# Hybrid attention and PEER block on 8 cores: where the early weights wait in SBUF, when the x rows are squared, and which engine issues three bias tables

## The chip, the cores and the metric

The kernel runs on the 8 cores of one Trainium2 chip, each core with its own copy of the inputs and its own 128 of the 1024 tokens. There is no communication between cores. The metric is the device time of the slowest core in microseconds, over one launch.

## The reference

```
xn   = rms_norm(x, norm_mix_g)                 # 1024 x 1024
proj = xn @ w_in                               # q,k,v of two attentions, and 2048 gate columns
ya   = sliding_window_sink_attention(...) @ w_up_a     # 8 heads of 64, window of 128, chunks of 64
yb   = differential_attention(...) @ w_up_b            # 4 heads, two maps each, over all earlier tokens
x    = x + (gate0 * ya + gate1 * yb) @ w_out
xn2  = rms_norm(x, norm_ffn_g)
q    = xn2 @ peer_wq                           # 8 heads, each scored against 2 x 128 keys
pick 16 of 128*128 experts for each token and head by the sum of two key scores
out  = rms_norm(x + sum over the 128 picks of gelu(xn2 . u[e]) * softmax share * v[e])
```

All of it is in float32. The keys and values of the differential attention are needed for all 1024 tokens, so each core projects them itself; queries, gates and all that follows are for its own 128 tokens.

## The kernel before

**Stages.** The first third (the "front", up to about 260 us) is projections, attention and the query for the experts. TensorE does each sensitive product in three passes of float32r: high part by high, high by low, low by high. So each weight chunk (1024 x 256, 1 MB, 32 in all besides the halved first one) is loaded to a raw buffer `w_raw`, ScalarE (ACT) copies its high part to `w_hi`, and VectorE (DVE) subtracts to get `w_lo`. This is the step ("split", n) on ACT and DVE. The rest (the "back") gathers one pair of expert rows for each token and pick, 128 indirect transfers of 1 MB, issued by GpSimd; DVE takes the dot product, ACT makes a scaled diagonal, TensorE adds.

**What sets the order.** `FRONT` is a list of steps written out by hand. PE, ACT and DVE each walk it and issue their share of each step, so each engine runs in the order of this list and waits by semaphores. SyncE (SP) has an order of its own, written out in its block: it issues every load, and where a buffer is still in use it waits, with all later loads behind it.

**Chunks.** They are numbered: 0 is V0, 1 to 4 the four query chunks, 5 the keys and values of the window attention ("SW"), 6 is V1, 7 and 8 the keys of the differential attention, 9 to 16 the gates, then U, O and W. `LATE` is 9. Before, chunk n below 9 goes to raw buffer n % 3, so chunk 3 needs the first buffer back, chunk 4 the second, chunk 5 the third.

**x.** It comes twice: transposed (`xg`, "x_gained", 8 tiles of 512 KB, multiplied by the gain, split to `xT`), and as rows (`x_raw`, 8 tiles of 512 KB) for the sum of squares on ACT (step "square"). "rstd" 0 needs squares 0 and 1, "rstd" 1 all eight. After "rstd" 1 come the scaling of v, the diagonals, the split of chunk 7, the masked window scores on DVE, their exponentials on ACT ("swa_softmax"), and the transposes of these on PE ("swa_turn", 0). `S["x_lo"]` counts the transposed tiles that are done.

**The bias tables.** `diff_tab` is one buffer of 512 KB, filled four times, once for each head of the differential attention. DVE reads it in ("scores", h) (L1073), and the table of the next head may be written when `S["masked"]` reaches h + 1. Before, SP issues all four, those of heads 1 to 3 by `load_table` among its weight loads.

Of the kernel before, what the change touches and what calls it, by code (L numbers as in the profile page):

```python
# [21 lines left out]
P = 128  # L22
D = 1024
T = 1024
KT = D // P
SLOTS = T // P
WC = 256
# [3 lines left out]
SWA_HEADS, DIFF_HEADS = 8, 4  # L31
# [15 lines left out]
LATE = NUMBER["G", 0]  # L47
SPLIT = [n for n, (kind, _) in enumerate(CHUNKS) if kind not in "UW"]
SPLIT_KB = [64, 80, 96, 8]
RAW_KB = [128, 136, 144, 24, 32, 40, 48, 112, 120, 80]  # L50
EARLY_RAW = 3
LATE_RAW = [0, 1, 2, 3, 0, 1, 4, 5, 6, 2, 3, 0, 1, 4, 5, 6, 7, 8, 2, 3, 0, 1, 4, 9]
# [18 lines left out]
def raw_slot(n):  # L71
    if n < LATE:
        return n % EARLY_RAW
    return LATE_RAW[n - LATE]

# [23 lines left out]
for _s in range(SLOTS):  # L99
# [8 lines left out]
    ("query", 0), ("split", 3), ("query", 1), ("query_out", 0), ("split", 4), ("square", 2), ("query", 2),  # L108
    ("query_out", 1), ("split", 5), ("query_out", 2), ("turn_q", 0), ("query", 3), ("turn_q", 1), ("square", 3),
    ("split", 6), ("swa_kv", 0), ("turn_q", 2), ("query_out", 3), ("square", 4), ("swa_kv", 1), ("square", 5),  # L110
    ("turn_q", 3), ("swa_kv_out",), ("lambda", 0), ("square", 6), ("square", 7), ("rstd", 1),
# [75 lines left out]
def build_program(nc):  # L187
# [20 lines left out]
    def at(name, kb, shape, dtype=F32):  # L208
        return nc.alloc_sbuf_tensor_at(name, shape, dtype, offset=16512 + int(kb * 1024))
# [11 lines left out]
    x_raw = [at(f"x_raw{s}", kb, [P, D]) for s, kb in enumerate((152, 156, 160, 164, 176, 203, 168, 152))]  # L221
    xg = [at(f"x_gained{s}", kb, [P, KT, P]) for s, kb in enumerate((203, 168, 172, 176, 180, 184, 188, 104))]
# [107 lines left out]
    with nc.Block() as block:  # L330
        @block.sync
        def _(eng):
# [17 lines left out]
            eng.dma_start(raw[0][:, :half, :], weights[0][:, :half, :]).then_inc(S["first_in"], 16)  # L350
            load_xT(1)
            eng.dma_start(raw[0][:, half:, :], weights[0][:, half:, :]).then_inc(w_in[0], 16)
            for s in range(2, SLOTS):
                load_xT(s)
            load(1)
            load_x(0)
            load_x(1)
            load(2)
# [5 lines left out]
            eng.dma_start(g_sub[:, :], subln_g.partition_broadcast(P)).then_inc(S["small_in"], 16)  # L364
            eng.wait_ge(S["x_lo"], SLOTS)
            load_x(2)
            load(4)
            load(5)
            load_x(3)
            load_x(4)  # L370
            load(6)
            for s in range(5, SLOTS):
                if s == SLOTS - 1:
                    eng.wait_ge(S["sumsq"], 1)
                load_x(s)
            eng.dma_start(swa_tab[:, :, :], swa_bias).then_inc(S["swa_tab_in"], 16)
            eng.dma_start(diff_tab[:, :], diff_bias[0]).then_inc(S["diff_tab_in"], 16)
            load(7)
# [3 lines left out]
            for n in range(8, LATE + EARLY_RAW):  # L382
# [3 lines left out]
            def load_table(h):  # L386
                eng.wait_ge(S["masked"], h)
                eng.dma_start(diff_tab[:, :], diff_bias[h]).then_inc(S["diff_tab_in"], 16)

            load_table(1)  # L390
            load_table(2)

            eng.wait_ge(S["k_sum"], NEAR_USED)
            for n in range(LATE + EARLY_RAW, LATE + 6):
                load(n)
# [3 lines left out]
            load_table(3)  # L399
# [340 lines left out]
        def _(eng):  # L740
# [6 lines left out]
            for step, *a in FRONT + BACK:  # L747
# [22 lines left out]
                elif step in ("split", "split_high"):  # L770
                    n = a[0]
                    eng.wait_ge(w_in[raw_slot(n)], raw_loads(n))
                    if before_split(n) is not None:
                        used_wait(eng, S, before_split(n))
                    elif n == NUMBER["G", 1]:
                        eng.wait_ge(S["k_sum"], NEAR_USED)
                    elif n == 2:
                        eng.wait_ge(S["x_lo"], SLOTS)
# [458 lines left out]
def weight_chunks(w_in, w_up_a, w_up_b, w_out, peer_wq):  # L1237

    swa_q = [QA + h * HD + d for j in range(4) for h in (j, 4 + j) for d in range(HD)]
    up = np.concatenate([w_up_a, w_up_b], axis=0)  # L1240
    columns = {"V": (w_in, VB), "G": (w_in, GL), "K": (w_in, KB), "U": (up, 0), "O": (w_out, 0), "W": (peer_wq, 0),
               "SW": (w_in, KA)}
    chunks = []
    for kind, c in CHUNKS:
        if kind == "Q":
            cols = (swa_q + list(range(QB, QB + 512)))[c * WC:(c + 1) * WC]
            m = w_in[:, cols]
        else:
# [36 lines left out]
```

## Time and profile before

| | us |
|---|---|
| median of 3 timed runs | 640.38 |
| range of the runs | 639.81 to 643.8 |
| profiled execution: span of the slowest core (core 6) | 642.4 |
| profiled execution: spans of the 8 cores | 627.1 to 642.4 |

For the profiled execution no time besides its spans is given. Its span is 2.0 us above the median and lies within the range of the runs. The time is that of the slowest core, so a change counts as far as it moves the last of the eight. Core 6 is the core shown where no other is named.

### The profile page before, as it was taken

What the parts mean: (1) busy time and instruction counts of PE and PEld (TensorE: products, weight loads), DVE (VectorE), ACT (ScalarE), POOL (GpSimd) and SP (SyncE); (2) the same over time, 40 slices, a digit from 0 to 9 for tenths busy, and PEclk for the clock granted to TensorE, in tenths of its full rate; (3) what the DMA queues carried; (4) which work ended last, traced back from release to release, by engine and by line L of the source; (5) the groups of instructions that cost most, each with busy time, mean ns of one, the idle gap of its engine ahead of it and who ended that gap; (6) DMA issues with size and microseconds to landing.
All of it is one profiled execution on the core that took longest, in us unless ns stands there. A gap on an engine that the chain in (4) does not pass through costs nothing.

```text
span 642.4 us, 5989 instructions; the slowest of 8 cores (627.1 to 642.4 us)
## 1 busy us (share of the span) xinstructions
PE 514.6 (80%) x2122; PEld 333.8 (52%) x2122; DVE 349.0 (54%) x812; ACT 195.7 (30%) x392; POOL 122.4 (19%) x133
## 2 busy tenths in 40 slices
PE   1998999999799998698667775777577667868795
PEld 1998898788798988543223332233222222323331
DVE  3944303467756575896655565565555564333444
ACT  3546852245553322332031021121121122110123
POOL 0000000000000051154232333234224222322300
PEclk9887999999888897799787878878989787887899
DMA  8999172046997859999999999999999999999994
GB/s 235 324 231 326 48 263 99 34 147 203 312 365 219 326 181 327 365 305 329 347 342 338 332 326 336 340 339 333 336 331 337 332 335 337 340 335 331 336 338 175
DMA packets 28398, 185.23 MB, mean 288 GB/s; under 512 B 3536, under 2 KB 3920, under 8 KB 7632
## 3 DMA queue, kind: packets, MB, share of 16 engines
q0 software_dynamic: 18576, 134.23, 61.7%
q1 hardware_dynamic: 9792, 50.61, 24.2%
q8 instruction: 17, 0.28, 0.2%
q14 instruction: 13, 0.11, 0.1%
HBM read 184.30 MB, written 0.52 MB: 288 GB/s over the span
## 4 chain that ended last, share of the span: by engine, by line
DMA 44%; PE 42%; DVE 8%; issue 3%; ACT 3%; SPq 0%; POOL 0%; DVEq 0%; POOLq 0%; ACTq 0%
DMA expert_rows<-experts,expert 39%; PE banks L732 14%; PE banks L182 6%; PE banks L184 6%; PE banks L183 6%; PE banks L487 5%; DMA w_raw<-weights 4%; DVE expert_rows L1206 3%; PE banks L467 2%; DVE w_lo L937 2%; PE banks L459 1%; DMA diff_tab<-diff_bias 1%; DVE x_gained L991 1%; ACT w_hi L742 1%; DVE xT L937 1%
## 5 line engine op out<-in xcount | busy, mean ns | idle before, releaser
L732 PE MATMUL banks<-expert_rows,diag 128*128 128x512 f32 x512 | 273.4, 695 | 98.2 <-ACT diag L912 98.2
L732 PEld LDWEIGHTS banks<-expert_rows,diag 128*128 128x128 f32 x512 | 111.3, 224 | 259.7 <-issue 134.0
L1206 DVE CUSTOM_DVE_ANT_0 expert_rows<-expert_rows,banks 128x1024 f32<-128x1024 f32 x128 | 155.4, 1219 | 155.4 <-DMA expert_rows<-experts,expert 155.1
L442 POOL DMA_INDIRECT expert_rows<-experts,expert x127 | 120.3, 948 | 485.5 <-PE banks L732 229.4
L182 PE MATMUL banks<-w_hi,xT 128*128 128x256 f32 x240 | 74.1, 309 | 17.9 <-DVE w_lo L937 15.7
L906 ACT ACTIVATE act<-hidden,rstd_sb 128x4 f32<-128x4 f32 (+2 forms) x39 | 11.5, 296 | 226.6 <-DVE hidden L1206 226.6
L937 DVE TENSOR_TENSOR w_lo<-w_raw,w_hi 128x2048 fp32r<-128x2048 f32 (+1 forms) x22 | 48.3, 2193 | 51.3 <-ACT w_hi L742 51.3
L183 PE MATMUL banks<-w_lo,xT 128*128 128x256 f32 x240 | 71.9, 300 | 0.0
L184 PE MATMUL banks<-w_hi,xT 128*128 128x256 f32 x240 | 71.8, 299 | 0.0
L912 ACT ACTIVATE diag<-ident_sb,act_w 128x128 f32<-128x128 f32 x128 | 41.9, 391 | 69.8 <-DVE act_w L1211 68.1
L182 PEld LDWEIGHTS banks<-w_hi,xT 128*128 128x128 f32 x240 | 50.5, 210 | 19.4 <-issue 13.8
L183 PEld LDWEIGHTS banks<-w_lo,xT 128*128 128x128 f32 x240 | 50.7, 211 | 0.2 <-issue 0.2
L184 PEld LDWEIGHTS banks<-w_hi,xT 128*128 128x128 f32 x240 | 50.6, 211 | 0.0
L742 ACT ACTIVATE w_hi<-w_raw 128x2048 fp32r<-128x2048 f32 (+1 forms) x22 | 40.0, 1827 | 15.2 <-DMA w_raw<-weights 10.5
L487 PE MATMUL banks<-xn2T,w_raw 128*128 128x128 f32 x256 | 34.9, 298 | 1.7 <-issue 1.6
L487 PEld LDWEIGHTS banks<-xn2T,w_raw 128*128 128x128 f32 x256 | 33.7, 214 | 2.4 <-issue 2.4
L182 PE MATMUL banks<-xT,w_hi 128*128 128x512 f32 x64 | 25.6, 400 | 0.0
L184 PE MATMUL banks<-xT,w_lo 128*128 128x512 f32 x64 | 25.0, 391 | 0.0
L183 PE MATMUL banks<-xT,w_hi 128*128 128x512 f32 x64 | 24.9, 390 | 0.0
L467 PE MATMUL banks<-w_raw,oT 128*128 128x256 f32 x64 | 15.9, 409 | 0.0
L467 PEld LDWEIGHTS banks<-w_raw,oT 128*128 128x128 f32 x64 | 13.0, 207 | 1.9
L1073 DVE CUSTOM_DVE_ANT_0 scores_diff<-banks,diff_tab 128x1024 f32<-128x1024 f32 x8 | 9.5, 1221 | 7.6 <-PE banks L184 3.8
(188 smaller groups left out, 447.7 us busy)
## 6 DMA issues: line engine op xcount, KB each, us to landing
w_raw<-weights SPq DMA_DIRECT2D x32, 1024.0 KB, 10.8
x_gained<-x_turned SPq DMA_DIRECT2D x8, 512.0 KB, 12.5
x_raw<-x_rows SPq DMA_DIRECT2D x8, 512.0 KB, 14.5
diff_tab<-diff_bias SPq DMA_DIRECT2D x4, 512.0 KB, 7.7
expert_rows<-experts,expert POOLq DMA_INDIRECT x127, 27.4
w_raw<-weights SPq DMA_DIRECT2D x2, 512.0 KB, 9.9
swa_tab<-swa_bias SPq DMA_DIRECT2D x1, 1024.0 KB, 17.1
gate_bias_sb<-gate_bias SPq DMA_DIRECT2D x1, 1024.0 KB, 6.4
```

What stands on the lines that cost most here:

```text
L182: nc.tensor.matmul(out, ah, bh, start=first, stop=False)
L183: nc.tensor.matmul(out, ah, bl, start=False, stop=False)
L184: return nc.tensor.matmul(out, al, bh, start=False, stop=last)
L442: eng.indirect_dma_start(rows[j % ROWS][:, :], None, experts, bass.IndirectOffsetOnAxis(expert[:, j:j + 1], 0)).then_inc(row_in[j % ROWS], 16)
L467: last = nc.tensor.matmul(to, left[:, k, :], raw[raw_slot(n)][:, k, :], start=start and k == k0, stop=stop and k == k1 - 1)
L487: last = nc.tensor.matmul(to, raw[raw_slot(n)][:, k, i * P:(i + 1) * P], x2T[:, k, :], start=k == 0, stop=k == KT - 1)
L732: last = nc.tensor.matmul(bank[:, 2 + b, :], diag[j % DIAGS][:, :], rows[j % ROWS][:, D + b * 512:D + (b + 1) * 512], start=False, stop=j ...
L742: nc.scalar.activation(dst, src, ACT.Copy, scale=scale).then_inc(S[name], 1)
L906: nc.scalar.activation(act[:, g], hidden[:, g], ACT.Gelu, scale=rs[:, 12:13]).then_inc(S["gelued"], 1)
L912: nc.scalar.activation(diag[j % DIAGS][:, :], ident, ACT.Copy, scale=act_w[:, j:j + 1]).then_inc(S["diag_made"], 1)
L937: nc.vector.tensor_tensor(dst, src, f32(hi), ALU.subtract).then_inc(S[name], 1)
L1206: nc.vector.tensor_tensor_reduce(out=u, in0=u, in1=x_ps, scale=1.0, scalar=0.0, op0=ALU.mult, op1=ALU.add, accum_out=hidden[:, j:j + 1]).t ...
```

## The change

Four things, all in the front:

1. **Raw buffers.** Two are added, at 152 and 160 KB (numbers 10 and 11). Chunk 3 goes to the first of them and chunk 4 to the second, chunk 5 to the first of all. Eight late assignments are renamed to match. The x tiles that lay there move. SP issues chunk 2 ahead of x rows 0 and 1, chunk 5 ahead of the wait for the transposed tiles, chunk 4 first behind it, then x rows 2 and 3, chunk 6, x rows 4 to 7, chunk 7. The window table now waits for six squares, the first differential table for eight.
2. **The first chunk.** Its two halves lie one after the other in DRAM, and both are issued ahead of transposed tile 1.
3. **Squares.** In `FRONT`, squares 2 to 5 move behind the query chunks.
4. **Tables 1 to 3.** ACT issues the table of head h + 1 in ("softmax", h), between the wait for `masked` and the exponentials.

```
-RAW_KB = [128, 136, 144, 24, 32, 40, 48, 112, 120, 80]
-EARLY_RAW = 3
+RAW_KB = [128, 136, 144, 24, 32, 40, 48, 112, 120, 80, 152, 160]
+EARLY_RAW = [0, 1, 2, 10, 11, 0, 1, 2, 0]
...
     if n < LATE:
-        return n % EARLY_RAW
+        return EARLY_RAW[n]
...
-            eng.dma_start(raw[0][:, :half, :], weights[0][:, :half, :]).then_inc(S["first_in"], 16)
-            load_xT(1)
-            eng.dma_start(raw[0][:, half:, :], weights[0][:, half:, :]).then_inc(w_in[0], 16)
+            eng.dma_start(raw[0][:, :half, :], halves[0]).then_inc(S["first_in"], 16)
+            eng.dma_start(raw[0][:, half:, :], halves[1]).then_inc(w_in[0], 16)
...
             load(1)
+            load(2)
             load_x(0)
             load_x(1)
-            load(2)
             load(3)
...
+            load(5)
             eng.wait_ge(S["x_lo"], SLOTS)
+            load(4)
             load_x(2)
-            load(4)
-            load(5)
             load_x(3)
-            load_x(4)
             load(6)
...
+            load(7)
+            eng.wait_ge(S["sumsq"], 6)
             eng.dma_start(swa_tab[:, :, :], swa_bias).then_inc(S["swa_tab_in"], 16)
+            eng.wait_ge(S["sumsq"], SLOTS)
             eng.dma_start(diff_tab[:, :], diff_bias[0]).then_inc(S["diff_tab_in"], 16)
-            load(7)
...
-            load_table(1)
-            load_table(2)
...
-            load_table(3)
...
                     eng.wait_ge(S["masked"], h + 1)
+                    if h + 1 < DIFF_HEADS:
+                        eng.dma_start(diff_tab[:, :], diff_bias[h + 1]).then_inc(S["diff_tab_in"], 16)
```

SP, the loads from chunk 2 on (`w_raw_65`, `66`, `67`, `75`, `76` are raw buffers 0, 1, 2, 10 and 11; `x_raw_75` to `82` before are the x rows 0 to 7, `77` to `84` in the changed program). Before:

```order
L339 DMA w_raw_67<-weights 128x2048
L339 DMA w_raw_65<-weights 128x2048 [waits w_lo]
L360 DMA ident_sb<-ident 128x128
...
L364 DMA subln_gain<-diff_subln_g 128x128
L342 DMA x_raw_77<-x_rows 128x1024 [waits x_lo]
L339 DMA w_raw_66<-weights 128x2048 [waits w_lo]
L339 DMA w_raw_67<-weights 128x2048 [waits w_lo]
L342 DMA x_raw_78<-x_rows 128x1024
L342 DMA x_raw_79<-x_rows 128x1024
L339 DMA w_raw_65<-weights 128x2048 [waits w_lo]
```

The same place in the changed program:

```order
L339 DMA w_raw_75<-weights 128x2048
L360 DMA ident_sb<-ident 128x128
...
L364 DMA subln_gain<-diff_subln_g 128x128
L339 DMA w_raw_65<-weights 128x2048 [waits w_lo]
L339 DMA w_raw_76<-weights 128x2048 [waits x_lo]
L342 DMA x_raw_79<-x_rows 128x1024
L342 DMA x_raw_80<-x_rows 128x1024
L339 DMA w_raw_66<-weights 128x2048 [waits w_lo]
L342 DMA x_raw_81<-x_rows 128x1024
```

Chunk 3 (`w_raw_65` before, `w_raw_75` now) has lost its wait; chunk 5 (`w_raw_67` before, `w_raw_65` now) stands ahead of chunk 4 (`w_raw_66` before, `w_raw_76` now), and x row 2, which stood ahead of both, behind them.

ACT, from the split of chunk 5 on. Before:

```order
L742 ACTIVATE qT<-banks 128x256 [waits q_turned] x2
L763 ACTIVATE squares,sumsq_sb<-x_raw_78 128x1024 [waits sumsq,x_in3]
L742 ACTIVATE w_hi_50<-w_raw_65 128x2048 [waits q_sum,w_in0]
L742 ACTIVATE qT<-banks 128x256 [waits q_turned]
L742 ACTIVATE q_rows<-banks,rstd_sb 128x256 [waits q_sum]
L763 ACTIVATE squares,sumsq_sb<-x_raw_79 128x1024 [waits sumsq,x_in4]
L763 ACTIVATE squares,sumsq_sb<-x_raw_80 128x1024 [waits sumsq,x_in5]
L742 ACTIVATE qT<-banks 128x256 [waits q_turned]
L742 ACTIVATE k_rows<-banks,rstd_sb 128x128 [waits lam_sum,swa_kv_sum]
```

The same place in the changed program:

```order
L733 ACTIVATE w_hi_50<-w_raw_66 128x2048 [waits q_sum,w_in1]
L733 ACTIVATE qT<-banks 128x256 [waits q_turned]
L733 ACTIVATE q_rows<-banks,rstd_sb 128x256 [waits q_sum]
L754 ACTIVATE squares,sumsq_sb<-x_raw_79 128x1024 [waits sumsq,x_in2]
L754 ACTIVATE squares,sumsq_sb<-x_raw_80 128x1024 [waits sumsq,x_in3]
L733 ACTIVATE qT<-banks 128x256 [waits q_turned]
L754 ACTIVATE squares,sumsq_sb<-x_raw_81 128x1024 [waits sumsq,x_in4]
L754 ACTIVATE squares,sumsq_sb<-x_raw_82 128x1024 [waits sumsq,x_in5]
L733 ACTIVATE k_rows<-banks,rstd_sb 128x128 [waits lam_sum,swa_kv_sum]
```

Behind the last copy to `qT`, four squares are left now (4, 5, and further down 6 and 7), where two were.

ACT around ("softmax", 2). Before:

```order
L742 ACTIVATE kT_hi_59<-kT_scaled_63 128x512 [waits k_scaled]
L833 ACTIVATE scores_diff_93,sum_d<-scores_diff_93,negmax_d 128x1024 [waits masked]
L833 ACTIVATE scores_diff_93,sum_d<-scores_diff_93,negmax_d 128x1024
L742 ACTIVATE w_hi_50<-w_raw_67 128x2048 [waits k_sum,w_in2]
L742 ACTIVATE w_hi_51<-w_raw_68 128x2048 [waits gate_sum,w_in3]
```

The same place in the changed program:

```order
L733 ACTIVATE kT_hi_59<-kT_scaled_63 128x512 [waits k_scaled]
L822 DMA diff_tab<-diff_bias 128x1024 [waits masked]
L824 ACTIVATE scores_diff_95,sum_d<-scores_diff_95,negmax_d 128x1024 x2
L733 ACTIVATE w_hi_50<-w_raw_65 128x2048 [waits k_sum,w_in0]
L733 ACTIVATE w_hi_51<-w_raw_68 128x2048 [waits gate_sum,w_in3]
```

The table's issue stands between the wait and the exponentials, and it has left SP's list, where it stood behind three chunk loads.

## Rows read from the trace of the kernel before

**Rows 1.** Spans of the cores, with the mean granted TensorE clock.

```profile
core 4: 642.0 us, clock 0.888
core 5: 638.1 us, clock 0.890
core 6: 642.4 us, clock 0.885
```

**Rows 2.** The page, part 4: the chain that ended last, share of the span by engine.

```profile
DMA 44%; PE 42%; DVE 8%; issue 3%; ACT 3%; SPq 0%; POOL 0%; DVEq 0%; POOLq 0%; ACTq 0%
```

**Rows 3.** Timelines: first gather of core 6, then core 5 (start, duration, engine, work, idle before).

```profile
228.66 1.07 POOL L442 DMA_INDIRECT expert_rows<-experts,expert  x1 [228.21 <-DVE expert L944]
...
220.15 1.07 POOL L442 DMA_INDIRECT expert_rows<-experts,expert  x1 [219.70 <-DVE expert L944]
```

**Rows 4.** Timeline of PE, core 6: the longest idle times ahead of 170 us.

```profile
51.72 0.58 PE L182 MATMUL banks<-w_hi,xT 128*128 128x256 f32 x1 [2.52 <-DVE w_lo L937]
...
157.26 0.44 PE L459 MATMUL banks<-ident_sb,scores_diff 128*128 128x128 f32 x2 [0.57 <-DVE scores_diff L1088]
...
166.71 0.63 PE L459 MATMUL banks<-ident_sb,o 128*128 128x128 f32 x4 [0.82 <-DVE negmax_d L1078]
...
169.29 0.35 PE L182 MATMUL banks<-w_hi,xT 128*128 128x256 f32 x1 [1.96 <-DVE gates L1105]
```

**Rows 5.** Timeline of ACT, core 6: the first half-chunk, and chunk 4.

```profile
10.41 1.06 ACT L742 ACTIVATE w_hi<-w_raw 128x1024 fp32r<-128x1024 f32 x1 [3.45 <-DMA w_raw<-weights]
...
47.43 1.92 ACT L742 ACTIVATE w_hi<-w_raw 128x2048 fp32r<-128x2048 f32 x1 [3.90 <-DMA w_raw<-weights]
```

**Rows 6.** Timelines: query chunk 3 on PE of core 4, chunk 4 on ACT of core 5.

```profile
50.76 0.42 PE L182 MATMUL banks<-w_hi,xT 128*128 128x256 f32 x1 [3.10 <-DVE w_lo L937]
...
44.17 1.92 ACT L742 ACTIVATE w_hi<-w_raw 128x2048 fp32r<-128x2048 f32 x1
```

**Rows 7.** Stretches of core 6: length, granted clock, DMA share, GB/s.

```profile
34.00:36.00 2.00, 0.81 0.91 107
...
38.00:40.00 2.00, 0.81 0.72 130
...
44.00:46.00 2.00, 1.00 1.04 332
```

**Rows 8.** Stretches of cores 6, 6 and 4: busy time (instructions) of each engine, clock, DMA.

```profile
51.00:57.80 6.80, 6.08 (x28) 6.08 (x29) 2.96 (x2) 2.30 (x4) 0.00 (x0) 0.50 1.00 348
170.40:173.80 3.40, 3.40 (x18) 3.40 (x17) 3.38 (x4) 2.65 (x3) 0.00 (x0) 0.50 0.98 323
...
50.80:57.00 6.20, 6.20 (x46) 6.20 (x47) 2.29 (x1) 3.87 (x7) 0.00 (x0) 0.81 0.97 330
```

**Rows 9.** Timelines of ACT, DVE and PE, core 6: from the squares to the window transposes.

```profile
61.88 1.06 ACT L763 ACTIVATE squares<-x_raw 128x1024 f32<-128x1024 f32 x1
...
64.47 0.38 ACT L742 ACTIVATE qT<-banks 128x256 f32<-128x256 f32 x1 [0.20 <-PE banks L459]
...
75.32 2.29 DVE L937 TENSOR_TENSOR w_lo<-w_raw,w_hi 128x2048 fp32r<-128x2048 f32 x1 [6.40 <-ACT w_hi L742]
...
85.22 0.19 ACT L824 ACTIVATE sink_term<-sink_term 128x8 f32<-128x8 f32 x1
...
86.54 0.60 PE L459 MATMUL banks<-ident_sb,scores_swa 128*128 128x128 f32 x4
```

**Rows 10.** Timeline of SP, core 6, and how long table 3 took to land.

```profile
148.43 1.28 SPq L339 DMA_DIRECT2D w_raw<-weights  x3
153.05 0.33 SPq L388 DMA_DIRECT2D diff_tab<-diff_bias  x1
...
DMA to landing us min/median/max: 10.8/10.8/10.8
```

**Rows 11.** Timelines of DVE: the scores of head 3 on core 6, then core 4.

```profile
163.98 1.22 DVE L1073 CUSTOM_DVE_ANT_0 scores_diff<-banks,diff_tab 128x1024 f32<-128x1024 f32 x1 [3.76 <-issue]
...
162.07 1.22 DVE L1073 CUSTOM_DVE_ANT_0 scores_diff<-banks,diff_tab 128x1024 f32<-128x1024 f32 x1 [3.24 <-issue]
```

More of the change, by code:

```diff
@@ L49 @@
 SPLIT_KB = [64, 80, 96, 8]
-RAW_KB = [128, 136, 144, 24, 32, 40, 48, 112, 120, 80]
-EARLY_RAW = 3
-LATE_RAW = [0, 1, 2, 3, 0, 1, 4, 5, 6, 2, 3, 0, 1, 4, 5, 6, 7, 8, 2, 3, 0, 1, 4, 9]
+RAW_KB = [128, 136, 144, 24, 32, 40, 48, 112, 120, 80, 152, 160]
+EARLY_RAW = [0, 1, 2, 10, 11, 0, 1, 2, 0]
+LATE_RAW = [1, 2, 0, 3, 1, 2, 4, 5, 6, 0, 3, 1, 2, 4, 5, 6, 7, 8, 0, 3, 1, 2, 4, 9]
 KEYS = [(0, 0), (0, 1), (1, 0), (1, 1), (2, 0), (3, 0), (2, 1), (3, 1)]
@@ L107 @@
 FRONT += [
[L108 to L111, printed above, removed]
+    ("query", 0), ("split", 3), ("query", 1), ("query_out", 0), ("split", 4), ("query", 2), ("query_out", 1),
+    ("split", 5), ("turn_q", 0), ("query_out", 2), ("query", 3), ("turn_q", 1), ("split", 6), ("swa_kv", 0),
+    ("turn_q", 2), ("query_out", 3), ("square", 2), ("swa_kv", 1), ("square", 3), ("turn_q", 3), ("square", 4),
+    ("square", 5), ("swa_kv_out",), ("lambda", 0), ("square", 6), ("square", 7), ("rstd", 1),
     ("value", 1, 0), ("turn_k",), ("value_out", 1), ("value_out", 2), ("value_out", 3), ("diagonals",), ("split", 7),
@@ L220, in build_program @@
     raw = [at(f"w_raw{s}", kb, [P, KT, WC]) for s, kb in enumerate(RAW_KB)]
-    x_raw = [at(f"x_raw{s}", kb, [P, D]) for s, kb in enumerate((152, 156, 160, 164, 176, 203, 168, 152))]
-    xg = [at(f"x_gained{s}", kb, [P, KT, P]) for s, kb in enumerate((203, 168, 172, 176, 180, 184, 188, 104))]
+    x_raw = [at(f"x_raw{s}", kb, [P, D]) for s, kb in enumerate((192, 199, 168, 176, 180, 184, 203, 188))]
+    xg = [at(f"x_gained{s}", kb, [P, KT, P]) for s, kb in enumerate((203, 168, 172, 176, 180, 184, 188, 164))]
     squares = at("squares", 124, [P, D])
@@ L349, in _ @@
             half = KT // 2
-            eng.dma_start(raw[0][:, :half, :], weights[0][:, :half, :]).then_inc(S["first_in"], 16)
-            load_xT(1)
-            eng.dma_start(raw[0][:, half:, :], weights[0][:, half:, :]).then_inc(w_in[0], 16)
-            for s in range(2, SLOTS):
+            halves = weights[0].rearrange("p k c -> (p k c)").rearrange("(h p k c) -> h p k c", h=2, p=P, k=half)
+            eng.dma_start(raw[0][:, :half, :], halves[0]).then_inc(S["first_in"], 16)
+            eng.dma_start(raw[0][:, half:, :], halves[1]).then_inc(w_in[0], 16)
+            for s in range(1, SLOTS):
                 load_xT(s)
             load(1)
+            load(2)
             load_x(0)
             load_x(1)
-            load(2)
             load(3)
@@ L364, in _ @@
             eng.dma_start(g_sub[:, :], subln_g.partition_broadcast(P)).then_inc(S["small_in"], 16)
+            load(5)
             eng.wait_ge(S["x_lo"], SLOTS)
+            load(4)
             load_x(2)
-            load(4)
-            load(5)
             load_x(3)
-            load_x(4)
             load(6)
-            for s in range(5, SLOTS):
-                if s == SLOTS - 1:
-                    eng.wait_ge(S["sumsq"], 1)
+            for s in range(4, SLOTS):
                 load_x(s)
+            load(7)
+            eng.wait_ge(S["sumsq"], 6)
             eng.dma_start(swa_tab[:, :, :], swa_bias).then_inc(S["swa_tab_in"], 16)
+            eng.wait_ge(S["sumsq"], SLOTS)
             eng.dma_start(diff_tab[:, :], diff_bias[0]).then_inc(S["diff_tab_in"], 16)
-            load(7)
             eng.wait_ge(S["swa_masked"], 1)
             eng.dma_start(bias[:, :], gate_bias.partition_broadcast(P)).then_inc(S["gate_bias_in"], 16)
-            for n in range(8, LATE + EARLY_RAW):
+            for n in range(8, LATE + 3):
                 load(n)
@@ L385, in _ @@
             eng.dma_start(gain_final[:, :], gains["norm_final_g"].partition_broadcast(P)).then_inc(S["gain_final_in"], 16)
-            def load_table(h):
-                eng.wait_ge(S["masked"], h)
-                eng.dma_start(diff_tab[:, :], diff_bias[h]).then_inc(S["diff_tab_in"], 16)
-            load_table(1)
-            load_table(2)
             eng.wait_ge(S["k_sum"], NEAR_USED)
-            for n in range(LATE + EARLY_RAW, LATE + 6):
+            for n in range(LATE + 3, LATE + 6):
                 load(n)
@@ L776, in _ @@
                         eng.wait_ge(S["k_sum"], NEAR_USED)
-                    elif n == 2:
-                        eng.wait_ge(S["x_lo"], SLOTS)
                     copy(wh[split_slot(n)][:, :, :], raw[raw_slot(n)][:, :, :], "w_hi")
@@ L1251, in weight_chunks @@
         chunks.append(m.reshape(KT, P, WC).transpose(1, 0, 2))
+    chunks[0] = chunks[0].reshape(P, 2, KT // 2, WC).transpose(1, 0, 2, 3).reshape(P, KT, WC)
     return np.ascontiguousarray(np.stack(chunks))
```

## The prediction

> **What bounds the kernel now.** I looked at the spans first [rows 1]: the two slowest cores are 6 and 4, 0.4 us apart, and core 5, a quick one of the same die, is 4.3 us ahead of core 6. The time can't fall by more than that unless core 5 gains too. Then the chain that ended last [rows 2]: it is transfers and TensorE. The transfers are the gathers of the back, which the change doesn't touch. They begin at 228.66 us on core 6 and at 220.15 on core 5 [rows 3], so the back takes 413.7 and 418.0 us, whatever the front did. What the front of a core gains, its end gains, so the question is what PE waits for ahead of its first gather. On core 6 it is little [rows 4]: 2.52 us for the low part of chunk 4 at 51.72, 0.57 at 157.26, 0.82 for the masked scores of head 3 at 166.71, and 1.96 at 169.29 for a gate that DVE does behind these scores. All else of this stretch is TensorE at work.
>
> Idle time costs more than itself. From 51.0 to 57.8 and from 170.4 to 173.8 core 6 was granted 0.50 of the clock, the 1.2 GHz level, and both stretches lie behind such an idle time [rows 4, 8]. In the first, 28 matmuls took 6.08 us, 0.217 each; on core 4 46 took 6.20, 0.135 each: 28 times the difference is 2.3 us lost. In the second, 18 took 3.40: 1.0 us lost. Yet core 4 waited 3.10 us at the same place and kept 0.81 [rows 6, 8], so a long wait doesn't always bring it.
>
> **Table 3 (a gain).** SP issues it at 153.05, behind three chunk loads of 148.43, and it lands 10.8 us later, at 163.9 [rows 10]. DVE has stood idle for 3.76 us when it starts the scores at 163.98, on core 4 for 3.24 [rows 11]. That is the landing of the table: no other input of these scores comes so late, and the row's "issue" says only that no semaphore of an engine ended the wait. Issued by ACT, the table goes out at about the same instant, since both wait for `masked`, but not behind what SP has queued. What it needs is between 1.6 us of pure transfer (512 KB at 332 GB/s [rows 7]) and the 10.8 of now. If it shares the engines half and half with the chunk loads that is 3.2 us, with about 2 for the start, so it lands near 158.3. DVE is free at 160.2 (163.98 less 3.76). So the whole wait goes: 3.8 us on core 6, 3.2 on core 4. PE's side says the same: 0.82 + 1.96 + 1.0 of slow clock is 3.8. Next in line is DVE's own work, which is in front of the scores today. The chunks of SP that share the engines come 1.6 us later; the gates that use them lie behind these scores and move up by 3.8, and the change issues the next chunk behind no table, so I cost this at nothing; uncovered it would be 1.6.
>
> The first thing that the row shows is a table that waits in a queue while DVE idles. The Trainium skill, "DMA: Bandwidth & Descriptors", section "Issuing engines are not separate DMA queues", says that transfers issued by any engine run on the same 16 engines and interleave, so another issuer brings no bandwidth. Taken as "no gain" this term would be 0; but the same page, section "Queues, rings and completion order", has each engine take turns between the queues, packet by packet, which lets a late small transfer of another queue pass. No row of this trace has loads from SP and ACT together, so the first reading is a rival below.
>
> **ACT's issue (a cost).** ACT now issues before each of three exponentials. ACT issued no transfer before. The nearest row is SP's issue of the same table, 0.33 us [rows 10]; three in a row took 1.28, 0.43 each. Between 0 and 0.6; I take 0.4. Two are hidden by PE's queue of keys; at head 2 PE does wait for the result, 0.57 us at 157.26 [rows 4], and this grows by 0.4. Net for the tables: 3.4 us gained on core 6, 2.8 on core 4. Tables 1 and 2 were early and stay so.
>
> **Chunk 4 (a cost, or a gain).** It lands at 47.4; ACT and DVE need 4.3 us more, and PE starts at 51.72 [rows 4, 5]. It gets a buffer of its own, so SP issues it some 4 us earlier. But the queue was then full up to 47 us: what counts is what is ahead. That was x row 2; now it is chunk 5. 512 KB more at 332 GB/s is 1.6 us later. Against it stands that the queue was not well used: from 34 to 40 us it moved 107 to 130 GB/s, at shares from 0.91 down to 0.72 [rows 7]. Chunk 5 will stand there to be moved. The unused share alone, 0.09 of 2 us and 0.28 of 4, is 1.3 us of work. Filled on every engine this leaves 0.3; but a chunk has landed only when the slowest of its 16 parts has, and that engine had less to fill, so I take +0.7. The ends are +1.6, and -2.3 if all of these 6 us ran at 332 GB/s (1.3 MB more, 3.9 us). On core 5 chunk 4 came 3.3 us sooner [rows 5, 6] and PE had no wait, so 0.7 costs it nothing.
>
> **Squares (a cost).** ACT's next copy to `qT` at 64.47 waits for PE [rows 9], so what ACT did ahead of it was covered. Behind it begins a chain without slack: squares, rstd, v, diagonals, split of chunk 7, DVE's low part at 75.32 right behind it, window scores, exponentials. It ends at 85.41, and PE takes the result up at 86.54: 1.1 us to spare. Two squares more, each 1.06 + 0.19 for the read-out of its sum, is 2.5 us. 1.1 is covered, 1.4 becomes a wait. It costs nothing ahead: chunk 6 is split one square earlier, but PE didn't wait for it. Ends: 0 if the chain has slack that I don't see, 2.5 if none is left. The window table, issued behind six squares (about 67 us), may take its 5 us and more: DVE wants it near 80.
>
> **Start.** Both halves of chunk 0 ahead of tile 1, and contiguous. The first half keeps ACT waiting until 10.41 [rows 5]. DVE does tile 1 ahead of the second low part, so the second half gains nothing. A faster first half could bring up to 2 us, but on cores 4 and 6 PE then just waits longer for chunk 4. I take 0. Chunk 2 ahead of x rows 0 and 1 delays the first square by some 3 us; PE has the work of the V chunk then. I take 0.
>
> **The sum.** Core 6: +0.7 + 1.4 - 3.4 = -1.3, so 641.1. Core 4: +0.7 + 1.4 - 2.8 = -0.7, so 641.3. Core 5: +1.4 and no more than a few tenths back, 639.5 or less. The slowest goes from 642.4 to 641.3, 1.1 us less; taken off the median of 640.38, which is 2.0 below this profile, that is **639.3 us**, with its own range of 637.5 to 641.5.
>
> **Rivals.** *Table no sooner:* if the loads of SP hold the engines, the table lands near 163 again, and +0.7 + 1.4 + 0.4 is 2.5 slower than before: 642.9. For: every engine was busy, the share in 170.4:173.8 is 0.98. Against: the transfer itself needs 1.6 us of the 10.8. *Clock (the slower side):* the wait for chunk 4 grows, and core 4, which kept its clock, loses it as core 6 did, 2.3 us. It decides as soon as core 4 is the last core: 641.3 + 2.3 is 1.2 over 642.4, so 641.6; with the upper end of chunk 4, 642.5. For: its wait is already longer than core 6's. Against: at 3.10 us it kept it. *Early loads do help:* chunk 4 comes 2.3 sooner. Core 6 then also keeps its clock, cores 4 and 6 fall below 639, and the last is core 5: 638.1 + 1.4 less what a faster start gives it, 0 to 2. That is 3 to 5 us less than 642.4: 636.5. For: the poor rates from 34 to 40 us. Against: the slowest part decides. *More than that:* squares cost nothing as well, 634 or less.
>
> **How the numbers follow.** Forecast 0.43, table no sooner 0.13, clock 0.14, early loads 0.22, more than that 0.06, and 0.02 for a loss beyond the ends (a chain that I overlook). The range takes in the four first: 635.3 to 643.2. 1% is 6.4 us, about what a measurement of this kernel can tell from no change: under 634.0 I give 0.05, over 646.8 0.02, between them 0.93.
>
> **What would show it.** In the profile after: table 3 lands within 6 us of its issue and DVE starts scores 3 right behind its other work; PE's waits of 0.82 and 1.96 are gone. PE's wait for `w_lo` near 52 us is still there on cores 4 and 6, 2 to 4 us. The window transposes wait about 1.4 us for ACT on all cores, core 5 too. Wrong would be: chunk 4 landing before 46 on core 6, no idle time ahead of the window transposes, or table 3 landing 9 us or more behind its issue.

## The result, and the profile after

Changed, the kernel takes 643.61 us at the median of 6 runs (642.06 to 644.69), against 640.6 of the kernel before beside it (638.6 to 643.8). The ratio is 1.0049, with an interval of 1.0033 to 1.0065: 3 us slower. The forecast was 639.3 with a range up to 643.2, so both sign and range missed, by little, and the interval leaves no doubt of the sign.

The profiled execution of the changed kernel is quicker than that of before shown above, 640.7 us against 642.4, which misleads: cores of before ran long stretches at 0.81 of the clock [rows 7], and no core of after does. A second profile of the kernel before (run 1), taken later and on another chip, has full clock there; on that chip the kernel before takes 640.1 us. Its spans and those of after (core, span, mean clock), first after:

```profile
core 3: 640.7 us, clock 0.906
core 4: 635.4 us, clock 0.915
core 5: 638.3 us, clock 0.896
core 6: 633.3 us, clock 0.904
```

And the kernel before, profiled again:

```profile
core 4: 624.7 us, clock 0.918
core 5: 636.3 us, clock 0.897
core 6: 626.5 us, clock 0.901
```

All comparisons of traces below are with this second profile. Since the cores of one execution differ by up to 12 us, I compare means over the eight cores; each number in this table is such a mean, read from the rows of all cores.

| mean of 8 cores, us | before, again | after | difference |
|---|---|---|---|
| PE's first matmul | 12.4 | 11.0 | -1.5 |
| chunk 4 landed | 44.1 | 45.3 | +1.1 |
| its low part ready (DVE) | 48.5 | 49.5 | +1.0 |
| PE's waits for low parts, 45 to 56 us | 1.9 | 3.1 | +1.2 |
| PE's waits from 58 to 92 us | 0 | 1.1 | +1.1 |
| scores 0 start on DVE | 110.5 | 113.6 | +3.2 |
| table 3 issued | 147.7 | 150.8 | +3.2 |
| from its issue to its landing | 9.6 | 10.7 | +1.1 |
| DVE's idle time ahead of scores 3 | 2.7 | 3.3 | +0.6 |
| PE's waits from 145 to 190 us | 3.3 | 4.2 | +0.9 |
| first gather | 217.7 | 221.6 | +3.9 |
| from there to the end | 414.0 | 415.5 | +1.5 |

Such a mean moves from profile to profile of kernels with the same loads: with SP's old order, chunk 4 landed at 43.6 to 45.5 us in the two profiles of before and those of runs 2, 5 and 8. So the +1.1 of chunk 4 isn't settled by this table, but by runs 6 and 7. The +1.1 of table 3 is: where SP issued it behind three chunks (runs 1, 3, 7, 8, 10) it landed after 9.3 to 9.9 us at the mean and DVE waited 2.2 to 2.8; where ACT issued it (the changed kernel, runs 2, 4, 6, 12), after 10.5 to 10.9, and DVE waited 3.1 to 3.4.

**Table 3** came no sooner. ACT's timeline on core 3, the slowest of after, shows the issue between the wait for `masked` and the exponentials, as planned (start, duration, engine, work, idle before; then, in the view of the tile, how long it took to land):

```profile
153.41 0.34 ACTq L822 DMA_DIRECT2D diff_tab<-diff_bias  x1
153.79 1.15 ACT L824 ACTIVATE scores_diff<-scores_diff,negmax_d 128x1024 f32<-128x1024 f32 x1 [3.63 <-DVE negmax_d L1069]
...
DMA to landing us min/median/max: 11.1/11.1/11.1
```

That answers [rows 10], where SP's took 10.8. Tables 1 and 2, which ACT issued into an empty queue at 122.6 and 131.9, took 3.4 and 3.3. The transfers of core 3, first from 153 to 158 us, then from 158 to 164.6, show why (queue, kind: packets, MB, share of the 16 engines; q1 is SP's, q10 ACT's):

```profile
q1 hardware_dynamic: 196, 1.46, 100.8%
...
DMA packets 350, 1.97 MB, mean 299 GB/s; under 512 B 45, under 2 KB 45, under 8 KB 173
...
q1 hardware_dynamic: 206, 1.45, 79.0%
q10 hardware_dynamic: 144, 0.52, 26.4%
```

ACT's table has a queue of its own, but nothing of it moves for 4.7 us after the issue; its first packet starts at 158.14. Then the two queues take turns. The second line, on the packet sizes, gives the exchange rate: 173 less 45 is 128 packets of the table, of 4 KB each, and 350 less 173 is 177 of SP's, of 8 KB. While both are active, from 158.1 to 163.8, each queue sends 20 to 27 packets per us, so the table gets about one byte in three, not half. On core 3 it landed at 164.5 us: it passed two of the four chunks that SP had issued ahead of it (landed at 156.0, 159.9, 165.2 and 169.8), but not the first two.

The wait for the first packet was 3.4 to 5.5 us on the 24 cores of this profile and those of runs 2 and 4. In it, SP's queue moved 1.2 to 1.5 MB on every one of these cores.

DVE's scores 3 and what PE waits for behind them, answering [rows 11] and the last of [rows 4], core 3:

```profile
164.63 1.23 DVE L1064 CUSTOM_DVE_ANT_0 scores_diff<-banks,diff_tab 128x1024 f32<-128x1024 f32 x1 [3.68 <-issue]
...
158.00 0.66 PE L450 MATMUL banks<-ident_sb,scores_diff 128*128 128x128 f32 x4 [0.95 <-DVE scores_diff L1079]
167.36 0.63 PE L450 MATMUL banks<-ident_sb,o 128*128 128x128 f32 x4 [0.74 <-DVE negmax_d L1069]
169.95 0.35 PE L182 MATMUL banks<-w_hi,xT 128*128 128x256 f32 x1 [1.96 <-DVE gates L1096]
```

The waits of 0.82 and 1.96 are still there as 0.74 and 1.96, and the one at head 2 has grown from 0.57 to 0.95, the 0.4 of ACT's issue.

**Chunk 4 and the start.** ACT's splits of the half-chunks and of chunk 4 on core 6, answering [rows 5], and PE's wait for it on cores 6 and 3, answering [rows 4, 6]:

```profile
8.90 1.06 ACT L733 ACTIVATE w_hi<-w_raw 128x1024 fp32r<-128x1024 f32 x1 [2.23 <-DMA w_raw<-weights]
10.55 1.06 ACT L733 ACTIVATE w_hi<-w_raw 128x1024 fp32r<-128x1024 f32 x1 [0.59 <-DMA w_raw<-weights]
...
44.96 1.91 ACT L733 ACTIVATE w_hi<-w_raw 128x2048 fp32r<-128x2048 f32 x1 [3.64 <-DMA w_raw<-weights]
...
49.25 0.39 PE L182 MATMUL banks<-w_hi,xT 128*128 128x256 f32 x1 [2.55 <-DVE w_lo L928]
...
51.76 0.58 PE L182 MATMUL banks<-w_hi,xT 128*128 128x256 f32 x1 [5.02 <-DVE w_lo L928]
```

With the first half there at 8.9 instead of 10.4, PE starts earlier, by 1.5 us at the mean of the cores. Most of this is gone before query chunk 3, which PE reaches only some 0.4 us earlier (46.5 us at the mean): at 14 to 15 us PE waits 0.3 to 1.1 us for the low part of the second half on every core, 0.5 more at the mean than before. At query chunk 3 now every core waits (0.9 to 5.5 us). Six of eight cores were granted half the clock there, for 3.4 or 6.8 us; in the second profile of before, two. Core 3 (columns as in [rows 8]):

```profile
52.00:57.00 5.00, 5.00 (x28) 5.00 (x29) 1.91 (x1) 0.19 (x2) 0.00 (x0) 0.60 0.97 334
```

**Squares.** PE of core 3, ahead of the transposes of the window attention's keys, and then ahead of a product of the values of the differential attention, next to the window transposes of [rows 9]:

```profile
66.92 0.44 PE L450 MATMUL banks<-ident_sb,k_rows 128*128 128x128 f32 x2 [0.92 <-ACT v_swa L733]
87.27 0.36 PE L182 MATMUL banks<-w_hi,xT 128*128 128x256 f32 x1 [0.15 <-ACT v L775]
```

Both stand on all eight cores, 1.06 to 1.08 together. Neither was there before.

**The half clock** has a price of its own. From the ready low part of chunk 4 to scores 0 took 62.7 us on the two cores of the changed kernel that kept the clock, 64.1 to 64.2 on the three that had half of it for 3.4 us, and 64.5 to 65.3 on the three that had it for 6.8.

### The profile page after: what moved, and what is told of

It is laid out like the page before. It is cut to its first block, busy times and chain, and to the rows that moved or that the text cites. A ratio compares the mean times of both kernels' runs of the same rounds, so it can differ in the third digit from the quotient of the medians.

```text
span 640.7 us, 5988 instructions; the slowest of 8 cores (633.3 to 640.7 us)
## 1 busy us (share of the span) xinstructions
PE 506.9 (79%) x2122; PEld 326.1 (51%) x2122; DVE 349.2 (55%) x812; ACT 195.9 (31%) x392; POOL 122.5 (19%) x133
## 4 chain that ended last, share of the span: by engine, by line
DMA 44%; PE 35%; DVE 9%; ACT 5%; issue 3%; another core or an unknown queue 2%; SPq 0%; POOL 0%; DVEq 0%; ACTq 0%; POOLq 0%
DMA expert_rows<-experts,expert 39%; PE banks L723 14%; PE banks L182 5%; PE banks L184 4%; PE banks L183 4%; PE banks L478 3%; DVE expert_rows L1197 3%; DMA w_raw<-weights 3%; PE banks L458 2%; DMA x_gained<-x_turned 1%; DVE xT L928 1%; DVE x_gained L982 1%; DMA diff_tab<-diff_bias 1%; ACT w_hi L733 1%
## 5 line engine op out<-in xcount | busy, mean ns | idle before, releaser
L182 PE MATMUL banks<-w_hi,xT 128*128 128x256 f32 x240 | 72.2, 301 | 18.5 <-DVE w_lo L928 16.3
L928 DVE TENSOR_TENSOR w_lo<-w_raw,w_hi 128x2048 fp32r<-128x2048 f32 (+1 forms) x22 | 48.1, 2192 | 45.8 <-ACT w_hi L733 45.5
L183 PE MATMUL banks<-w_lo,xT 128*128 128x256 f32 x240 | 70.0, 292 | 0.0
L184 PE MATMUL banks<-w_hi,xT 128*128 128x256 f32 x240 | 70.0, 292 | 0.0
L182 PEld LDWEIGHTS banks<-w_hi,xT 128*128 128x128 f32 x240 | 48.3, 201 | 20.3 <-issue 11.5
L183 PEld LDWEIGHTS banks<-w_lo,xT 128*128 128x128 f32 x240 | 48.4, 202 | 0.2 <-issue 0.2
L184 PEld LDWEIGHTS banks<-w_hi,xT 128*128 128x128 f32 x240 | 48.2, 201 | 0.0
L733 ACT ACTIVATE w_hi<-w_raw 128x2048 fp32r<-128x2048 f32 (+1 forms) x22 | 39.9, 1827 | 10.9 <-DMA w_raw<-weights 7.8
L458 PE MATMUL banks<-w_raw,oT 128*128 128x256 f32 x64 | 14.3, 379 | 0.0
L182 PEld LDWEIGHTS banks<-xT,w_hi 128*128 128x128 f32 x64 | 12.0, 188 | 2.7 <-issue 0.4
```

Source lines behind the costliest of these rows:

```text
L182: nc.tensor.matmul(out, ah, bh, start=first, stop=False)
L183: nc.tensor.matmul(out, ah, bl, start=False, stop=False)
L184: return nc.tensor.matmul(out, al, bh, start=False, stop=last)
L458: last = nc.tensor.matmul(to, left[:, k, :], raw[raw_slot(n)][:, k, :], start=start and k == k0, stop=stop and k == k1 - 1)
L733: nc.scalar.activation(dst, src, ACT.Copy, scale=scale).then_inc(S[name], 1)
L928: nc.vector.tensor_tensor(dst, src, f32(hi), ALU.subtract).then_inc(S[name], 1)
```

## The experiments

All ratios are to the kernel before on the same chip. There were three chips: runs 2, 3, 6 and 9 (kernel before 633.9 us), runs 1, 5, 10 and 11 (640.1), and runs 4, 7, 8 and 12 (640.0). Of these the changed kernel was measured on the third alone. "Core mean" is the mean of all cores' spans over the timed runs.

**1. The kernel before, once more.** No edit.

> The kernel before, unchanged, for a profile on this chip. The profile of before that the prediction rests on had cores at 0.81 of the clock from 22 to 40 us; here I expect full clock there, PE at query chunk 3 about 3 us earlier, and so a wait of PE for chunk 4 on most cores (1 to 4 us) where cores 0, 2 and 5 of that profile had none.

It gave the trace used above. In it seven of eight cores wait near query chunk 3, 0.9 to 4.4 us in all. PE gets there at 46.1 to 48.6 us; in the first profile the cores that waited got there at 47.7 to 49.2, and cores 2 and 5 so late that they didn't wait.

**2. Tables alone.** Before, with ACT's issue of tables 1 to 3 and nothing else:

```
-            load_table(1)
-            load_table(2)
...
-            load_table(3)
...
+                    if h + 1 < DIFF_HEADS:
+                        eng.dma_start(diff_tab[:, :], diff_bias[h + 1]).then_inc(S["diff_tab_in"], 16)
```

> The kernel before, with only part 4 of the change: ACT issues tables 1 to 3. One-line theory (a transfer issued by ACT still stands behind the chunk loads that SP has issued, and now behind four of them): table 3 has its first packet 4 us or more after its issue and lands 10 to 12 us after it on the slow cores, DVE waits 3 to 4 us ahead of the scores of head 3 on all cores, and the time is 1 to 3 us above the kernel before (ratio 1.002 to 1.005). Bypass theory (the one of the prediction; what went wrong lies elsewhere): the table lands within 6 us and the time is 2 to 3.5 us below (0.995).

1.0013 (0.9991 to 1.0034), core mean +1.7 us. Table 3 took 10.7 us at the mean, DVE waited 3.3. Core 5, all three tables:

```profile
L825 ACTq DMA_DIRECT2D diff_tab<-diff_bias x3: 335/335/382, 116.8 to 147.6; - x3
...
DMA to landing us min/median/max: 3.2/3.3/11.1
```

So the late landing is no effect of the other three parts of the change.

**3. The changed kernel, tables by SP.** The reverse edit of run 2, made to the changed kernel, with `load_table(3)` at its old place: behind three gate chunks and ahead of the fourth, number 17.

> The changed kernel with part 4 undone: SP issues the tables where it did before. One-line theory: table 3 stands behind three chunks instead of four, lands 8 to 11 us after its issue, and the time falls 1 to 3 us below the changed kernel's 643.6, to 641 to 642.5. If part 4 does no harm: 643.6 within 0.7. If it brought the gain that was predicted and the rest cost more: 646 or more.

1.0062 (1.0043 to 1.0081). Table 3 landed 9.7 us after its issue at the mean, though strictly behind SP's chunks; DVE waited 2.7. Behind three chunks in SP's queue it comes 1 us sooner than from a queue of its own. In the time no gain shows against the changed kernel's 1.0049 and 1.0074 (run 12), all intervals overlapping.

**4. The changed kernel, one chunk fewer in front of table 3.** Before, three chunks stood ahead of it, in the changed kernel SP has sent a fourth. Here SP holds that one (number 17) until head 2 is masked, which is when ACT issues the table:

```
+            eng.wait_ge(S["masked"], 3)
             for n in range(NUMBER["U", 0], NUMBER["U", 2]):
                 load(n)
```

> The changed kernel, but SP holds chunk 17 back until the scores of head 2 are done, so that table 3, issued by ACT, has three chunk loads ahead of it and not four. One-line theory: its first packet comes 1 to 3 us sooner than 4.7 us behind its issue, it lands 2 to 3 us sooner (8 to 9 us), DVE waits 1 to 2 us less, and the time falls by 0 to 1.5 us below the changed kernel. Theory that the engines merely alternate between the two issuers' packets: first packet and landing as in the changed kernel, since the three chunks already fill all 16 engines.

1.0078 (1.0052 to 1.0104). Landing 10.9 us at the mean, DVE's wait 3.4. On core 3 the first packet of the table starts 5.5 us after the issue (4.7 in the changed kernel), on core 0 4.7 (3.4); at the mean of the cores it is 4.6, against 4.1 in run 12, the changed kernel on the same chip. The queues of the first 5 us, from 150 to 155, the landing, and DVE's scores 3:

```profile
q1 hardware_dynamic: 164, 1.21, 102.1%
...
DMA to landing us min/median/max: 11.5/11.5/11.5
...
161.96 1.23 DVE L1065 CUSTOM_DVE_ANT_0 scores_diff<-banks,diff_tab 128x1024 f32<-128x1024 f32 x1 [4.06 <-issue]
```

So a fourth chunk issued earlier is not what makes the table wait for its first packet. (Chunk 17 isn't absent: it goes out at the same instant as the table, 150.3 us on core 3.) What holds the table back is open; the 1.2 to 1.5 MB that SP's queue moved in between was the same here, with three chunks queued ahead, as with four.

**5. Two table buffers.** The kernel before, with the tables of heads 1 and 3 in a buffer of their own (the place of `gain_final`, which is loaded later), all by SP:

```
+                if h > 1:
+                    eng.wait_ge(S["masked"], h - 1)
+                eng.dma_start(diff_tabs[h % 2][:, :], diff_bias[h]).then_inc(S["diff_tab_odd_in" if h % 2 else "diff_tab_in"], 16)
...
             load_table(2)
+            load_table(3)
...
-            load_table(3)
```

> The kernel before, with two table buffers: the tables of heads 1 and 3 go to the place of the final gain (which is loaded later), so that table 3 is issued by SP right behind the scores of head 1 and not of head 2. If the wait for table 3 is what it seems, it lands by 137 us, the 2 to 4 us that DVE stands idle ahead of the scores of head 3 go on every core, and the time falls by 2 to 3.5 us, ratio 0.9945 to 0.997. If the wait is made up for later: 1.000.

0.9962 (0.9946 to 0.9978), 637.54 us against 640.13: the quickest version of this study. Core 4, issue and landing of table 3, then scores 3 of DVE, now without a wait:

```profile
128.23 0.33 SPq L388 DMA_DIRECT2D diff_tab<-diff_bias  x1
...
DMA to landing us min/median/max: 3.3/3.3/3.3
...
156.75 1.22 DVE L1073 CUSTOM_DVE_ANT_0 scores_diff<-banks,diff_tab 128x1024 f32<-128x1024 f32 x1
```

The prediction's value for this wait was about right (3.8 and 3.2 on its two cores): first gather at 214.6 at the mean, 3.1 us ahead of run 1. But the time fell by 2.6 and the core mean by 1.1. In its profile the back took 419.3 us, against 414.4 to 414.8 of runs 7, 8 and 10. The gathers of core 5 ran at 332 GB/s from 240 to 600 us, first here, then in run 10's kernel:

```profile
240.00:600.00 360.00, 265.38 (x496) 110.22 (x495) 197.72 (x517) 67.24 (x177) 109.62 (x116) 0.81 0.99 332
```

```profile
240.00:600.00 360.00, 257.47 (x522) 109.27 (x521) 200.04 (x522) 67.62 (x178) 109.79 (x116) 0.85 0.99 336
```

Cores 1 to 7 are between 332 and 334 here; in run 10, 335 or 336 on six of the eight. 134 MB at 332 instead of 335 are 3.6 us. Here all first gathers lie within 4.8 us (212.4 to 217.1), in run 1 within 9.4. That is not enough to make the gathers slow: in run 11 the first gathers lie within 5.4 us (212.6 to 218.0), and its cores ran at 333 to 335. The cause is open.

**6. Chunk 4 ahead of chunk 5.** The changed kernel, with two lines of SP exchanged:

```
-            load(5)
             eng.wait_ge(S["x_lo"], SLOTS)
             load(4)
+            load(5)
```

> The changed kernel with chunk 4 issued ahead of chunk 5, both behind the wait for the transposed tiles. Theory that the order of the two decides: chunk 4 lands 3 us earlier, at 41 to 44 us instead of 44 to 47.5, PE's wait ahead of query chunk 3 falls from 2 to 5.5 us to 0 to 2, its clock stays up, and the time falls by 3 to 5 us, to 639 to 641. Rival (the slowest engine of the queue sets the landing, whatever is ahead): chunk 4 still lands after 44 on most cores and the time stays within 1 us of 643.6.

1.0021 (1.0001 to 1.0041). Chunk 4 landed at 41.8 at the mean instead of 45.3, PE's wait fell from 3.1 to 0.9, and one core instead of six was at half clock near 50 us. Core 3, which waited longest of these:

```profile
43.09 1.91 ACT L733 ACTIVATE w_hi<-w_raw 128x2048 fp32r<-128x2048 f32 x1 [3.87 <-DMA w_raw<-weights]
...
47.38 0.38 PE L182 MATMUL banks<-w_hi,xT 128*128 128x256 f32 x1 [2.79 <-DVE w_lo L928]
```

A megabyte in front costs 3.5 us against the changed kernel's profile, and 3.1 against run 3's, which has the changed order and ran on the same chip. At 332 GB/s [rows 7] it is 3.2: the idle share of the queue from 34 to 40 us absorbed none of it. In the time that is about half of the change's loss, if the ratios of different chips may be compared.

**7. The loads' order alone.** The kernel before, with the buffers and SP's order of the changed kernel, but its own first chunk, squares and tables. The diff is that of `RAW_KB`, `EARLY_RAW`, the x tiles and SP's loads shown above.

> The kernel before, with only the new raw buffers, the new places of the x tiles and SP's new order (part 1). Theory that chunk 5 ahead of chunk 4 is the largest cost: chunk 4 lands 1 to 2 us later than before, PE waits 2 to 5 us for it on most cores, and the time is 1.5 to 2.5 us above before (ratio 1.002 to 1.004), the larger part of the changed kernel's 3. If part 1 only costs together with the earlier start of part 2: ratio 1.001 or less.

1.0037 (1.0017 to 1.0058), core mean +2.5. Chunk 4 landed at 47.0, against 45.0 in run 8, which has the old order, on the same chip, and 44.1 in run 1 on another. PE waited 4.1 us, 5.6 on core 6. By its median this is the dearest of the four parts.

**8. Squares alone.** The kernel before with the four squares behind the query chunks:

```
-    ("query", 0), ("split", 3), ("query", 1), ("query_out", 0), ("split", 4), ("square", 2), ("query", 2),
...
+    ("turn_q", 2), ("query_out", 3), ("square", 2), ("swa_kv", 1), ("square", 3), ("turn_q", 3), ("square", 4),
+    ("square", 5), ("swa_kv_out",), ("lambda", 0), ("square", 6), ("square", 7), ("rstd", 1),
```

> The kernel before, with only squares 2 to 5 moved (part 3). Theory: PE waits 0.9 us at the turned keys and some tenths near 84 us on every core, as in the changed kernel, and the time rises by 0.7 to 1.5 us (ratio 1.001 to 1.0025). The forecast's working had 1.4 us. Rival (it is made up for before the gathers): 1.000.

1.0021 (0.9995 to 1.0046), so the time alone doesn't resolve it; core mean +1.3. PE, core 3: the same two waits as in the changed kernel.

```profile
61.21 0.44 PE L459 MATMUL banks<-ident_sb,k_rows 128*128 128x128 f32 x2 [0.98 <-ACT v_swa L742]
81.56 0.36 PE L182 MATMUL banks<-w_hi,xT 128*128 128x256 f32 x1 [0.15 <-ACT v L786]
```

**9. The changed kernel, squares back.** The reverse of run 8's edit.

> The changed kernel with squares 2 to 5 in the order of before. Squares theory: the waits of PE for ACT at the turned keys (0.9 us) and ahead of the window transposes go, scores 0 begin 1 to 2 us earlier against PE's start of query chunk 3, and the time falls by 1 to 2 us to about 642. If the squares are hidden: 643.6. Against it stands that x row 2 now lands behind chunk 4, so that square 2 holds up the split of chunk 5 by up to 2 us: if that reaches PE, nothing is gained.

1.0040 (1.0015 to 1.0065). Both waits are gone on all cores. The time is within the interval of the changed kernel's, so the 1 us isn't resolved here.

**10. The first chunk alone.** The kernel before, with both halves contiguous and ahead of transposed tile 1:

```
-            load_xT(1)
-            eng.dma_start(raw[0][:, half:, :], weights[0][:, half:, :]).then_inc(w_in[0], 16)
-            for s in range(2, SLOTS):
+            eng.dma_start(raw[0][:, half:, :], halves[1]).then_inc(w_in[0], 16)
+            for s in range(1, SLOTS):
```

> The kernel before, with only part 2: the halves of chunk 0 contiguous and both ahead of tile 1. Theory that a head start is given back at chunk 4: PE starts 1.5 to 2.5 us earlier, its wait ahead of query chunk 3 grows by about as much less what the faster start gives the queue, and the time is the same within 1 us. Rival (the whole queue moves up with the first half): chunk 4 lands 1.5 to 2 us earlier too, and the time falls by 1.5 to 2 us, ratio 0.997.

0.9986 (0.9967 to 1.0005), core mean -0.4. PE starts 1.5 us earlier than in run 1 and the first gather comes 0.4 earlier. Chunk 4 lands at 43.6 against 44.1, and PE waits near query chunk 3 for 1.6 us at the mean, against 1.9. So the head start isn't given back in this wait, as expected above: PE reaches the chunk only some 0.4 us earlier. Of the rest, 0.5 us is a longer wait at 14 to 15 us; what takes the remainder is open.

**11. A combination.** The changed kernel with chunk 4 first, squares back, and two table buffers by SP.

> The changed kernel with chunk 4 ahead of chunk 5, the squares in the order of before, and two table buffers issued by SP. If the costs found so far add up (chunk order about 2.5 us, squares about 1, tables from ACT about 1.5, wait for table 3 about 3): 5 to 8 us below the changed kernel, 1 to 4 us below the kernel before, ratio 0.994 to 0.998. If square 2, whose row lands behind chunk 4 and 5, holds up ACT: ratio 1.000 or more.

0.9971 (0.9951 to 0.9992): better than before, not better than run 5. ACT and PE of core 3 show what the parts do to each other:

```profile
47.38 1.06 ACT L762 ACTIVATE squares<-x_raw 128x1024 f32<-128x1024 f32 x1 [2.69 <-DMA x_raw<-x_rows]
...
51.48 0.41 PE L458 MATMUL banks<-ident_sb,q_rows 128*128 128x128 f32 x2 [1.28 <-ACT qT L741]
53.08 0.43 PE L182 MATMUL banks<-w_hi,xT 128*128 128x256 f32 x1 [1.19 <-DVE w_lo L934]
```

The square of x row 2 is back at its early place, but this row is loaded behind chunks 4 and 5 now. ACT stands for it (2.2 to 3.2 us on all eight cores), the queries are turned late, and PE waits 1.28 and 1.19 us. Squares' place and rows' place in the queue go together.

**12. The changed kernel, once more.** No edit.

> The changed kernel on the chip of these runs, for the comparison of the parts: ratio 1.0035 to 1.006 as measured before. PE's waits near 50 us are 2 to 5 us on all cores, 1.07 us near 63 and 84 us, DVE's wait for table 3 is 2.5 to 4.

1.0074 (1.0044 to 1.0104). Its means are those of the first time: PE's waits 3.5 near 50 us and 1.05 from 58 to 92, table 3 10.5 us. Slower by 0.5 to 0.7% on two chips.

**The parts against the whole.** Order +0.37%, squares +0.21%, tables +0.13%, first chunk -0.14% add up to +0.57%. The changed kernel has +0.49% and +0.74%. In core means +2.5, +1.3, +1.7 and -0.4 make 5.1 us, against 4.7 in run 12. The parts alone account for the loss, as far as four intervals of about 0.2% each, 0.4% together, can say.

## Why the prediction was wrong

**Table 3, the failed step.** The term was -3.4 us on core 6 and -2.8 on core 4, with the table landing near 158.3 because it shares the engines "half and half with the chunk loads", "with about 2 for the start". Measured: +0.6 of wait on DVE, +0.9 on PE. Two sizes in it were wrong. The start took 4.7 us on core 3, where an empty queue took 1.1; and the share was about a third in bytes, so that 512 KB took 5.8 us and not 3.2. 4.7 + 5.8 and 0.6 to the completion are the 11.1. SP's own place, behind three chunks but ahead of the fourth, was the better one, by about 1 us in five profiles of each kind. What I had as a rival of 0.13, "table no sooner", is what happened: +0.7 + 1.4 + 0.4 gave 642.9, and the ratio on the median before gives 643.5. That the two are so close is partly luck: this rival counts nothing for the half clock and nothing for a table that lands later than before.

Two rules of the Trainium skill, "DMA: Bandwidth & Descriptors", bear on this. Section "Queues, rings and completion order" lets an engine take turns between queues packet by packet: the trace agrees from 158.1 us on, with the packets' own sizes as the exchange rate, and for the 4.7 us ahead of that it shows no turn at all. Section "Issuing engines are not separate DMA queues" has another issuer save only the time that the issue takes. The result agrees as far as no gain came of it, but it was a loss: 10.7 us against 9.6.

**What the wait costs was about right.** That DVE idles for the table and PE for DVE, and that nothing else comes as late, is what run 5 shows: without the wait, the first gather is 3.1 us earlier.

**ACT's issue** costs 0.4 us at head 2, as predicted (0.57 to 0.95).

**Chunk 4** was +0.7, ends -2.3 and +1.6. Between the profiles its low part comes 1.0 later, with the quicker first chunk helping. By itself the order costs more: 2.0 us by runs 7 and 8 on one chip, 2.9 by runs 7 and 1 on two, above my upper end. I had credited 1.3 us for unused share of the engines; run 6 shows that none was to be had. On core 6 chunk 4 landed before 46, at 45.0, one of my signs of being wrong; but in the second profile of before it lands at 44.1 there, so this is no sign that the early loads help.

**Where it costs.** "On core 5 [...] 0.7 costs it nothing" and "PE then just waits longer" hold for the profile that I read, in which PE was slowed to 0.81 from 23 to 40 us. At full clock PE gets to query chunk 3 earlier (run 1), so that nearly every core waits for chunk 4, and a later landing is paid by each. The half clock behind the wait, my rival "clock", came on six cores, though not on core 4, for which I had it. It came on 5 to 7 cores with chunk 5 ahead of chunk 4 (the changed kernel, runs 3, 4, 7 and 12), and on 0 to 4 with the old order (runs 1, 2, 5, 8 and 10). From the ready low part to scores 0 the time grew by 2.1 us: 1.07 of it is the squares, and the other 1.0 fits the price of the half clock measured above, 1.4 to 2.6 us on each core that has it.

**Squares** were +1.4; 1.07 us on every core, and +1.3 in the core mean of run 8. The size is about right. The place isn't: I put the wait ahead of the window transposes, and 0.92 of it stands at the keys' transposes, 20 us earlier, where ACT reads out k and v behind two more squares. I had taken that read-out as covered.

**Start** was 0 for the slowest core, because PE would "just wait longer" for chunk 4. Little came of the head start indeed (run 10: -0.4 in the core mean), but for another reason: PE reaches query chunk 3 only some 0.4 us earlier, and in run 10 it waits no longer there.

**The premise** that a core's end gains what its front gains was too simple. In the changed kernel the loss passed through (front +3.9, time +3.0); in run 5, of 3.1 us in front 1.1 was left in the core mean.

The whole, per core: +1.0 (chunk 4) + 1.1 (squares) + 1.0 (clock) + 0.8 (table 3, from its issue to the first gather) is 3.9 us to the first gather.

## What to carry to other kernels

Here a late transfer got past the end of a full queue by another issuer, but not past its first 1.2 to 1.5 MB, and then it shared; behind three chunks that was no gain. What helped was to free its destination earlier with a second buffer, and to place it in the queue ahead of what isn't urgent. Loading a chunk that isn't needed yet ahead of the one that PE needs next cost its bytes over the full rate here, in spite of the idle share that the profile showed in front of it. Before judging where a wait costs, look whether the profiled execution ran at the full clock there: a slowed engine hides the waits of the others.

## What the runs showed of the hardware

- A 512 KB load by ACT with no other load under way (table 1) landed in 3.1 to 3.7 us. Behind three or four chunks of 1 MB that SP had issued in the 5 us before, its first packet started only 3.4 to 5.5 us after the issue, while SP's queue moved 1.2 to 1.5 MB (all cores of the changed kernel and of runs 2 and 4). From then on the queues alternated about packet for packet, 4 KB of the one for 8 KB of the other: 137 packets of SP's against the table's 128 on core 3.
- A half chunk of 512 KB as one contiguous block, ahead of other loads, was there at 7.8 to 8.9 us, over the cores of the changed kernel, instead of 9.5 to 11.1 in run 1, where it comes in pieces of 4 KB with an x tile behind it. Which of the two differences counts wasn't separated.
- In run 5 the back ran at 332 to 334 GB/s on seven cores, where run 10 had 335 to 336 on six, and two thirds of what the front had gained were gone at the end. Why isn't known.
- A core that was granted half the clock for 3.4 us at query chunk 3 began scores 0 1.4 to 1.5 us later behind its low part than one that kept it, and for 6.8 us 1.8 to 2.6 later (changed kernel).
